# The first model's feed-forward up-projection run over the residual before its root mean square is known

### What does this kernel compute?

```python
def rms_norm(x, g):
    xf = x.astype(jnp.float32)
    y = xf * lax.rsqrt(jnp.mean(xf * xf, axis=-1, keepdims=True) + EPS)
    return (y * g.astype(jnp.float32)).astype(x.dtype)
...
        x = x + merged @ w_out[l]
        h = rms_norm(x, norm_ffn[l])
        ff_g, ff_u = jnp.split(h @ ffn_up[l], 2, axis=-1)
        ff_g = causal_dwconv(ff_g, ffn_conv_w[l], ffn_conv_b[l])
        x = x + (jax.nn.gelu(ff_g) * ff_u) @ ffn_down[l]
```

### What was edited?

In both layers of the first model, the up-projection's operand is now x times gain, without the root. It is split into hi and lo as soon as a tile of x is made. The feature tiles are stored in the order in which they come (`out.order`), so `pe_feature` takes an order of weight tiles. The sums of squares and the spreading of the root run on PE between the matmuls of slot 1 of turn 0. The root is copied to an SBUF tile, `root_wide`, and VectorE multiplies it in: for banks 0 and 1 while it moves them to the padded tile (ScalarE's copy of before), for banks 2 and 3 in a multiplication of its own ahead of the one by the gelu. The turn-over matmuls are gone from this norm. The other norms are as before.

```diff
+    def pe_first_plain(self, pe, u, n, order, sums, spread):
...
+            for at, k in enumerate(order):
+                if s == 0:
+                    pe.wait_ge(n.hi, at + 1)
+                for t in (0, 1):
+                    b, cols = 2 * s + t, slice(t * P, t * P + P)
+                    if at == 0:
+                        pe.wait_ge(n.x, order.index(b) + 1)
...
+                if s == 1 and at == 1:
+                    sums(pe)
+                if s == 1 and at == 3:
+                    spread(pe)
...
+    def plain(self, gain):
...
+        def act_part(act):
+            self.act(act)
+            k.schedule.hi(act, last_u, 0)
+            for i, m in enumerate(self.order):
+                act.wait_ge(n.x, i + 1)
+                if i == KD - 2:
+                    act.wait_ge(k.ring.done[1], last_u)
+                k.nc.scalar.activation(k.hi[:, i, :], k.x[:, m, :], ACT.Copy, scale=gain(m)).then_inc(n.hi, 1)
+                if i == KD - 2:
+                    k.schedule.hi(act, last_u, 1)
+                k.square_act(act, n, i, m)
+            k.root_act(act, n)
+            act.wait_ge(n.spread, 1)
+            k.nc.scalar.activation(root_wide, k.ps[:, 6, :], ACT.Copy).then_inc(root_ok, 1)
...
         def act_part(act):
-            act.wait_ge(pad_zero, 1)
 
             def turn(i):
                 act.wait_ge(ada_used, i + 1)
                 act.dma_start(ada_w, adav[:, :, bass.ds(i * 512, 512)]).then_inc(ada_in, 16)
-                for t in (0, 1):
-                    self.wait_tile(act, i + u, t)
-                    nc.scalar.activation(pad[t][:, 3:3 + S], ps[:, t, :], ACT.Copy)\
-                        .then_inc(ring.bank_free[t], 1)
-                    act.drain().then_inc(pad_ok, 1)
...
-            dve.drain().then_inc(pad_zero, 1)
+            dve.wait_ge(root_ok, 1)
 
             def conv(i):
                 for t in (0, 1):
+                    self.wait_tile(dve, i + u, t)
+                    nc.vector.tensor_tensor(pad[t][:, 3:3 + S], ps[:, t, :], root_wide, ALU.mult)\
+                        .then_inc(ring.bank_free[t], 1)
                     dve.drain()
-                    dve.wait_ge(pad_ok, i * 2 + (t + 1))
...
             def product(i, t):
-                dve.wait_ge(gelu_ok, i * 2 + (t + 1))
                 self.wait_tile(dve, i + u, 2 + t)
                 dst = A[:, bass.ds(i * 2 + (self.HID + t), 1), :].rearrange("p a n -> p (a n)")
-                nc.vector.tensor_tensor(dst, ps[:, 2 + t, :], g[t], ALU.mult).then_inc(ring.bank_free[2 + t], 1)
+                nc.vector.tensor_tensor(dst, ps[:, 2 + t, :], root_wide, ALU.mult).then_inc(ring.bank_free[2 + t], 1)
+                dve.drain()
+                dve.wait_ge(gelu_ok, i * 2 + (t + 1))
+                nc.vector.tensor_tensor(dst, dst, g[t], ALU.mult)
```

More of the change, by code:

```diff
@@ L355, in param, with pe_feature @@
         return self.cols[:, buf, row:row + n]
-    def pe_feature(self, pe, u, spent=None, between=None, done=0):
+    def pe_feature(self, pe, u, spent=None, between=None, done=0, order=range(KD)):
         ring, hi, lo = self.ring, self.hi, self.lo
@@ L372, in pe_feature @@
                     pe.wait_ge(ring.bank_free[b], u)
-                for k in range(KD):
+                for at, k in enumerate(order):
                     cols = slice(t * P, t * P + P)
                     last = three_pass(self.nc, self.ps[:, b, :], (wh[:, k, cols], wl[:, k, cols]),
-                                      (hi[:, k, :], lo[:, k, :]), k == 0, k == KD - 1)
-                    if spent is not None and b == 3 and k in (1, 3):
+                                      (hi[:, at, :], lo[:, at, :]), at == 0, at == KD - 1)
+                    if spent is not None and b == 3 and at in (1, 3):
                         last.then_inc(spent, 1)
@@ L448, in six_dve @@
             add(0, 1)
-        elif j == 1:
+        elif j in (1, 3):
             add(2, 3)
@@ L902, in norm, with pe_part, sums, spread @@
         return Parts(None, pe_part, act_part, dve_part)
+    def plain(self, gain):
+        k, n, last_u = self.k, self.n, self.u0 + self.pairs
+        root_wide, root_ok = k.arena[:, k.KI, :], k.core.sem(self.tag + "root_wide")
+        def pe_part(pe):
+            self.pe(pe, lambda i: None)
+        def sums(pe):
+            pe.wait_ge(n.pair, 7)
+            k.sum_slot(pe, n, 0, True, True).then_inc(n.summed, 1)
+        def spread(pe):
+            k.spread_pe(pe, n, k.token_cols(0), 6)
+        def act_part(act):
[12 more added lines that the diff above has]
+            k.nc.scalar.activation(root_wide, k.ps[:, 6, :], ACT.Copy).then_inc(root_ok, 1)
+        def dve_part(dve):
+            def lo_of(i):
+                m = self.order[i]
+                dve.wait_ge(n.hi, i + 1)
+                k.nc.vector.scalar_tensor_tensor(k.lo[:, i, :], k.x[:, m, :], gain(m), k.hi[:, i, :].bitcast(FP32),
+                                                 ALU.mult, ALU.subtract).then_inc(n.lo, 1)
+            self.dve(dve)
+            for i in range(KD):
+                self.add_dve(dve, i)
+                if i == 0:
+                    k.schedule.lo(dve, last_u, 0)
+                else:
+                    lo_of(i - 1)
+                if i in (3, 5):
+                    k.six_dve(dve, n, i // 2 - 1)
+            lo_of(KD - 1)
+            k.schedule.lo(dve, last_u, 1)
+            k.six_dve(dve, n, 2)
+            k.six_dve(dve, n, 3)
+            self.free_banks(dve)
+            k.rstd_dve(dve, n)
+        return Parts(None, pe_part, act_part, dve_part), sums, spread, root_wide, root_ok
     def norm_twice(self, nxt):
@@ L2024, in gates_attention, with ffn_up @@
         return Parts(sp_part, pe_part, act_part, dve_part)
-    def ffn_up(self, n, ada, mod_at, params, down):
+    def ffn_up(self, out, add_up, spread, root_wide, root_ok, ada, mod_at, params, down):
         adav = ada.rearrange("(k p) n -> p k n", p=P)
@@ L2179, in front @@
         out.bank_ready = merge.bank_ready
-        n1 = out.norm(lambda k: self.col("norm_ffn", k))
+        n1, *late = out.plain(lambda k: self.col("norm_ffn", k))
         def hidden(i, s):
@@ L2185, in front @@
         params = nxt.params()
-        up = self.ffn_up(out.n, ada, mod_at, params, self.down)
+        up = self.ffn_up(out, *late, ada, mod_at, params, self.down)
         early = self.down.early()
```

29 lines of the change are left out of this document (20 added, 9 removed).

### What does the profiler show before the change?

One profiled execution on the slowest core, in us unless ns is written; L12 is line 12 of the kernel. 1 busy time (PEld: TensorE's weight loads), 2 busy tenths in 40 slices (PEclk: granted clock), 3 DMA queues, 4 the chain that ended last, 5 costly groups with the idle time before them and its releaser, 6 DMA issues. The chain is left out here.

```text
span 3591.6 us, 53181 instructions
## 1 busy us (share of the span) xinstructions
PE 3524.8 (98%) x21547; PEld 2899.6 (81%) x21547; DVE 2133.1 (59%) x2993; ACT 1397.9 (39%) x1599; POOL 0.2 (0%) x4
## 2 busy tenths in 40 slices
PE   8999999999999999999999999999999999999998
PEld 6778888887877788888878878988888778888887
DVE  6888465876368884558763657653233667652233
ACT  6455433343255544333432434233222443332223
POOL 0000000000000000000000000000000000000000
PEclk9999999999999999999999999999999999999999
DMA  4222223554232222226542331132222330122322
GB/s 130 80 78 64 81 84 105 201 187 163 85 87 84 72 70 75 90 98 207 187 164 82 96 129 49 49 108 93 95 94 85 104 128 27 61 106 96 102 94 70
DMA packets 273303, 364.38 MB, mean 101 GB/s; under 512 B 22636, under 2 KB 218976, under 8 KB 271840
## 3 DMA queue, kind: packets, MB, share of 16 engines
q1 hardware_dynamic: 247856, 311.34, 26.9%
q10 hardware_dynamic: 25264, 50.43, 4.0%
HBM read 351.79 MB, written 9.96 MB: 101 GB/s over the span
## 5 line engine op out<-in xcount | busy, mean ns | idle before, releaser
L249 PE MATMUL banks<-act_hi,w_hi 128*128 128x512 f32 x4064 | 1607.4, 396 | 23.5 <-issue 6.3
L251 PE MATMUL banks<-act_hi,w_lo 128*128 128x512 f32 x4064 | 1584.3, 390 | 0.0
L250 PE MATMUL banks<-act_lo,w_hi 128*128 128x512 f32 x4064 | 1582.8, 389 | 0.0
L171 DVE TENSOR_TENSOR w_lo<-w_raw,w_hi 128x2048 fp32r<-128x2048 f32 (+1 forms) x280 | 629.2, 2247 | 636.2 <-ACT w_hi L165 632.1
L249 PEld LDWEIGHTS banks<-act_hi,w_hi 128*128 128x128 f32 x4064 | 762.8, 188 | 220.0 <-issue 46.8
L251 PEld LDWEIGHTS banks<-act_hi,w_lo 128*128 128x128 f32 x4064 | 762.2, 188 | 162.3
L250 PEld LDWEIGHTS banks<-act_lo,w_hi 128*128 128x128 f32 x4064 | 762.9, 188 | 157.6 <-issue 3.8
L165 ACT ACTIVATE w_hi<-w_raw 128x2048 fp32r<-128x2048 f32 (+1 forms) x280 | 526.6, 1881 | 910.0 <-PE banks L251 846.6
L2115 DVE SCALAR_TENSOR_TENSOR arena<-arena,small 128x512 f32<-128x512 f32 x168 | 126.3, 752 | 12.9
L249 PE MATMUL banks<-w_hi,act_hi 128*128 128x256 f32 x384 | 111.0, 289 | 3.6 <-DVE w_lo L171 3.6
L250 PE MATMUL banks<-w_lo,act_hi 128*128 128x256 f32 x384 | 109.3, 285 | 0.0
(11 more groups left out here) (387 smaller groups left out, 3428.4 us busy)
## 6 DMA issues: line engine op xcount, KB each, us to landing
w_raw<-in_w_in SPq DMA_DIRECT2D x98, 1024.0 KB, 5.4
w_raw<-in_ffn_up SPq DMA_DIRECT2D x48, 1024.0 KB, 5.3
arena<-in_ada_w ACTq DMA_DIRECT2D x24, 2048.0 KB, 8.1
w_raw<-in_w_gu SPq DMA_DIRECT2D x44, 1024.0 KB, 5.1
w_raw<-in_ffn_down SPq DMA_DIRECT2D x24, 1024.0 KB, 4.9
w_raw<-in_w_down SPq DMA_DIRECT2D x20, 1024.0 KB, 4.9
w_raw<-in_w_out SPq DMA_DIRECT2D x16, 1024.0 KB, 4.9
w_raw<-in_w_branch SPq DMA_DIRECT2D x12, 1024.0 KB, 5.1
```

What stands on the lines that cost most here:

```text
L171: self.core.nc.vector.tensor_tensor(view(self.lo[:, s]), view(self.raw[:, s]), view(self.hi[:, s]).bitcast(FP32), ALU.subtract)\
L249: nc.tensor.matmul(out, wh, ah, start=first, stop=False)
L250: nc.tensor.matmul(out, wh, al, start=False, stop=False)
L251: return nc.tensor.matmul(out, wl, ah, start=False, stop=last)
```

### How fast was the old version?

| what | us |
|---|---|
| median of 3 runs (lowest, highest) | 3592.83 (3591.5, 3595.72) |
| span of the profiled execution | 3591.6 |
| TensorE busy in it | 3524.8 (98%) |
| VectorE busy | 2133.1 (59%) |
| ScalarE busy | 1397.9 (39%) |
| granted TensorE clock, mean | 0.993 |

### What happened to the run time?

About level: a run takes 0.33% more time than it did.

| | us |
|---|---|
| after, median of 7 runs (lowest, highest) | 3605.06 (3602.92, 3606.86) |
| before, median of 7 runs on the same chip | 3593.89 (3590.17, 3595.72) |
| ratio, 95% interval | 1.0033 [1.0023, 1.0043] |
| span of the profiled execution, after (before) | 3605.1 (3591.6) |

What follows compares the result with a forecast made beforehand. PE was busy 98% of the span, but VectorE set the stage's end. Down-projection delays of 3.3 and 4.5 us plus 1.6 of clock gave + 9.4: span 3591.6 to 3601.0, median 1.2 above, 3602 us; range 3595 to 3612.

Steps and rivals of the forecast that it cites:

- The start: Norm to turn 1, first layer: PE goes on at once, waits some 4.5 us; 1.7 us won of 10.7.
- VectorE's turn: Up-projection loop: four added multiplications lengthen VectorE's turn from 18.95 to 21.73 us, against PE's 21.76; all slack gone.
- The second case: VectorE's turn only 21.2 to 21.6 us, moved drain or register operations hidden; about + 3 us, 3596; chance 0.28.
- The end: Turn 11 to down-projection: lost slack delays the down-projection by 3.3 us in the first layer, 4.5 in the second.
- the `ada_w` piece: Turn 11: the piece lands 8.2 us after issue, so condition 11 starts 1.4 us after slot 1's lo part.
- the 6 to 8 that I gave as a sign: PE ahead of the down-projection: a wait of 6 to 8 us in both layers would show the forecast right.
- The clock: Matmuls behind PE's wait at the down-projection run at 1.2 GHz: 1.4 us first layer, 0.2 second, 1.6 together.
- The sum: Both layers' later down-projections and the lower clock: 3.3 + 4.5 + 1.6 = + 9.4 us.
- The rival in which VectorE sets PE's pace: VectorE's turn above 21.95 us, or turn 0's `ada_w` piece late: + 19 us, 3612; chance 0.13.
- the faster one: The norm's 7 us on PE are kept, turn 1 starts 6 us sooner a layer: - 8 us, 3585; chance 0.07.

Runs made afterwards that it cites:

- the last kernel but one: After, with condition and fold of turn 11 last, slot 0 of turn 1 split ahead of the root, turn 0's condition later, VectorE's turns written out: 3578.0 us.
- the start alone: After without any multiplication by the root in the up-projection; operand split, sums and spreading still early: 3595.85 us, ratio 1.0009.
- half the load: After without the root on banks 2 and 3, so two multiplications a turn instead of four: 3595.69 us, ratio 1.0011.
- slot 0 ahead: After with slot 0 of turn 1 split ahead of the root: 3600.66 us; with turn 11's condition and fold moved late as well: 3591.69 us.
- the written-out loop: After with VectorE's loop over turns 0 to 10 written out with constant addresses and counts: 3596.51 us, ratio 1.0013.
- the late fold: After with turn 11's condition last on VectorE and the fold at the end of the down-projection's first slot: 3589.22 us, ratio 0.9989.

### Why was the prediction right?

**The start.** Forecast: the root's copy done at 618.8, turn 0 done on PE at about 623, a wait of 4.5 us up to 627.5, slot 1 of turn 1 at 640.6. Measured: the first multiplication by the root at 618.29, turn 0 done at 622.9, 4.42 us, 627.33, 640.58. The wait comes from `conv(0)` ahead of the lo part, as said, and moving that lo part ahead moved the wait.

**VectorE's turn.** Forecast 21.73 us from the gaps of the earlier trace rows. Measured 21.85 in the first layer ((856.77 - 638.24) / 10) and 21.73 in the second ((1851.15 - 1633.89) / 10). The 0.12 goes with a gap of 0.2 us ahead of the seventh L2188, in each turn of the first layer and none of the second; it is 1.2 us over the stage. The second case, a turn of 21.4 or less because drains cost nothing, fell: the gaps are there, 0.16 to 0.30. What the prediction overlooked stood in the same turn of the trace before, which the earlier trace rows leave out:

```profile
650.40 5.71 DVE L2115 SCALAR_TENSOR_TENSOR arena<-arena,small 128x512 f32<-128x512 f32 x7
```

These seven of the condition stand behind a drain each, with constant addresses, and start 0.83 apart at 0.75 each: a gap of 0.07 to 0.08, and not "at least 0.17". So a drain by itself puts off the next start by some 0.15 us (0.07 behind the end instead of 0.08 ahead of it, an estimate from these rows), and the loop's registers do the rest. The Trainium skill, in VectorE: DVE Perf Modes, section "The DRAIN you can't avoid", says that behind each instruction there is a flush in any case, and that a semaphore costs nothing extra. The trace of after agrees: the second L2201 of the turn above waits for semaphores long raised, and starts at 658.64, 0.08 before L2204 has ended. But it speaks of that flush and of semaphores, not of drain instructions. I had taken the added drains for nothing too (21.3 us), and that no trace here bears out: the gap behind them was 0.16 to 0.30 in the loop and 0.09 to 0.10 written out.

**The end.** Forecast + 3.3 and + 4.5 us for the start of the down-projection, measured from the first addition + 4.7 (289.96 against 285.22) and + 3.2 (287.27 against 284.06). From condition 11 to the down-projection I had 18.5 us, it was 18.45 in both. The terms that were off are the turn in the first layer (1.2), the `ada_w` piece (9.0 us to land, not 8.2: a wait of 2.26, not 1.4; in the second layer 1.20), and the start of turn 1 in the second, 0.7 earlier. The wait on PE was 8.81 and 7.30 us instead of some 7; the first is over the 6 to 8 that I gave as a sign.

**The clock.** Forecast 1.6 us for both layers. In the first, nine matmuls took 883.25 - 879.76 = 3.49 us up to the ninth's start, 1.7 more than eight steps of 0.227; this answers to the 1.4. The first wait of turn 1 also lowered the clock, and cost 1.8 us inside the two that PE had there, as said.

**The sum.** Forecast + 9.4, the stretches give + 9.65. That they are so near is luck in part: with the clock, the forecast was + 4.7 and + 4.7 for the two layers, and they came to + 6.3 and + 3.3, the first 1.6 too low and the second 1.4 too high. The median moved by 11.2, and the 1.5 us beyond the stretches have no cause here. The rival in which VectorE sets PE's pace did not come, nor did the faster one; its two conditions, an early lo part for turn 1 and a turn below 21.0 us, are what the last kernel but one gave it, and with the end repaired and the condition of turn 0 moved too it was 14 us faster than before.

**What the load explains.** The prediction puts the whole loss down to VectorE's slack, used up by four instructions a turn. The experiments say: for the larger part. By the stretches the start alone, with VectorE's turn short, is at + 4.2, and with half the load at + 3.4. With the start alone PE comes to the down-projection no earlier than before, because the last `ada_w` piece holds VectorE, and PE's longer wait there brings the lower clock. The forecast has a wait for `ada_w` (1.4 us) and the clock (1.6 us) in its sum, but doesn't say that this part stays when the load goes.

**What failed** in the expectations behind it. I put the early start alone at 3589, on the view that without the load it would keep 1.7 us a layer or more; it kept less than 1, because a wait of 5.03 us cost 2.9 us of clock where 4.42 had cost 1.8, and the `ada_w` piece took the rest. For the same reason the kernel with one product was 5 us above its 3591, and slot 0 ahead gained nothing with the new end, since the condition of turn 0 waits for its piece. What sets how long that piece takes (7.7 to 11.8 us over all traces) was not tried.

### What carries over to other kernels?

Ask of the engine that sets the end of a stage how much slack it has over the whole loop, and charge an edit its gaps as well as its instructions; here 2.8 us of arithmetic and gaps a turn (18.95 to 21.73 us, beside PE's 21.76) used up a lead of 5 us. A start that is made earlier is worth only what the queue behind it can follow: here it was worth nothing, then 8 us, when a 7.9 us job that nobody waits for was moved behind the one that PE waits for, at both ends of the loop, and the loop was written out. Try to break up a long wait of the matmul engine: here 4.9 us in one piece brought the lower clock behind it, 1.0 and 1.7 us in two did not.

### What did the runs show of the hardware?

The price of PE's waits, in us lost to the 1.2 GHz level behind them: behind 2.93 us nothing, behind 3.10 us 1.4, behind 3.41 us (the written-out loop) 0.3, behind 4.42 us 1.8, behind 5.03 us (the early start alone) 2.9, behind 8.81 us 1.7. It is not in order of length, and why is open. Writing a loop out with constant addresses took 1.2 us off a turn of 21.9 us on VectorE, with the same 3077 instructions that count as busy; what went are register operations. Behind an explicit drain the next instruction started 0.07 to 0.10 us after the end of the one before where no register operation stood between, 0.16 to 0.30 where one or more did, against 0.08 before the end without a drain. The gap of 0.2 us ahead of one fixed instruction in the first layer's loop is absent in the second layer's, which is the same code at another place. With the late fold it stands ahead of the seventh in the first layer and ahead of the third in the second. It is absent in the written-out loop too, where single gaps of 0.44 us come now and then. Why is open.
